# Splitting the first half of a GLU's weights, with its low parts between the first softmax steps

**Profile.** One profiled execution on the slowest core, in us unless ns is written; L12 is line 12 of the kernel. 1 busy time (PEld: TensorE's weight loads), 2 busy tenths in 40 slices (PEclk: granted clock), 3 DMA queues, 4 the chain that ended last, 5 costly groups with the idle time before them and its releaser, 6 DMA issues.

```text
span 1178.2 us, 20258 instructions
## 1 busy us (share of the span) xinstructions
PE 1172.0 (99%) x8494; PEld 1103.0 (94%) x8494; DVE 750.3 (64%) x759; ACT 426.0 (36%) x516; POOL 137.0 (12%) x83
## 2 busy tenths in 40 slices
PE   9999999999999999999999999999999999999998
PEld 7676576799999999999999999999999999999998
DVE  7899899889776565554455555446554545565454
ACT  6110022985444333333333433333433333433331
POOL 0511603000000001100000100000100000110000
PEclk9999999999999999999999999999999999999999
DMA  7543334424455444554554465455445545445553
GB/s 291 169 127 119 118 117 158 155 93 159 152 182 182 165 161 161 166 174 161 167 173 162 144 191 166 161 166 173 145 162 189 168 161 165 157 154 187 171 170 117
DMA packets 55192, 190.29 MB, mean 162 GB/s; under 512 B 7864, under 2 KB 10168, under 8 KB 54712
## 3 DMA queue, kind: packets, MB, share of 16 engines
q1 hardware_dynamic: 54824, 188.79, 48.3%
q10 hardware_dynamic: 288, 0.30, 0.1%
HBM read 185.82 MB, written 5.28 MB: 162 GB/s over the span
## 4 chain that ended last, share of the span: by engine, by line
PE 93%; DVE 4%; issue 1%; ACT 1%; DMA 1%; SPq 0%
PE psum L1380 93%; DVE states L747 1%; DVE turn L747 1%; DVE states L944 1%; DMA h_t<-in_x 1%; DVE out_turn L747 0%; DVE out_turn L986 0%; PE psum L1501 0%; ACT gate L608 0%; DVE q_t L1004 0%; ACT L517 0%; ACT L532 0%; DVE q_t L747 0%; ACT au L517 0%; ACT mov_b L544 0%
## 5 line engine op out<-in xcount | busy, mean ns | idle before, releaser
L738 DVE TENSOR_TENSOR w_lo<-w_raw,w_hi 128x1024 fp32r<-128x1024 f32 x292 | 407.1, 1406 | 385.4 <-ACT w_hi L451 384.6
L1380 PE MATMUL psum<-mov_b,w_hi 128*128 128x288 f32 x2624 | 522.4, 295 | 0.3 <-ACT gate L608 0.3
L451 ACT ACTIVATE w_hi<-w_raw 128x1024 fp32r<-128x1024 f32 x292 | 306.2, 1058 | 481.4 <-PE psum L1380 480.6
L1380 PEld LDWEIGHTS psum<-mov_b,w_hi 128*128 128x128 f32 x2624 | 419.8, 188 | 1.6 <-issue 0.7
L1380 PE MATMUL psum<-mov_a,w_hi 128*128 128x288 f32 x2048 | 406.6, 295 | 0.0
L1380 PE MATMUL psum<-mov_b,w_lo 128*128 128x288 f32 x1312 | 385.4, 294 | 0.0
L1380 PEld LDWEIGHTS psum<-mov_a,w_hi 128*128 128x128 f32 x2048 | 327.7, 188 | 0.1
L1380 PE MATMUL psum<-mov_a,w_lo 128*128 128x288 f32 x1024 | 300.7, 294 | 0.0
L1380 PEld LDWEIGHTS psum<-mov_b,w_lo 128*128 128x128 f32 x1312 | 247.6, 189 | 0.0
L1380 PEld LDWEIGHTS psum<-mov_a,w_lo 128*128 128x128 f32 x1024 | 193.3, 189 | 0.0
L1380 PE MATMUL psum<-x_g,w_raw 128*128 128x288 f32 x640 | 162.1, 410 | 0.4 <-ACT x_g L461 0.4
(11 more groups left out here) (182 smaller groups left out, 518.7 us busy)
## 6 DMA issues: line engine op xcount, KB each, us to landing
w_raw<-in_w SPq DMA_DIRECT2D x335, 512.0 KB, 3.3
h_t<-in_x SPq DMA_DIRECT2D x3, 576.0 KB, 9.1
out_y<-h_t SPq DMA_DIRECT2D x3, 576.0 KB
b_w<-in_b SPq DMA_DIRECT2D x1, 1024.0 KB, 7.6
c_w<-in_c SPq DMA_DIRECT2D x1, 1024.0 KB, 7.5
k_cache<-in_kc SPq DMA_DIRECT2D x1, 1024.0 KB, 5.5
v_cache<-in_vc SPq DMA_DIRECT2D x1, 1024.0 KB, 7.4
out_kc<-in_kc SPq DMA_DIRECT2D x1, 992.0 KB
```

Source lines behind the costliest of these rows:

```text
L451: nc.scalar.activation(hi3[:, n % SLOTS, :], raw3[:, n % SLOTS, :], ACT.Copy) \
L738: nc.vector.tensor_tensor(lo3[:, n % SLOTS, :], raw3[:, n % SLOTS, :], hi3[:, n % SLOTS, :].bitcast(F32), ALU.subtract) \
L1380: return nc.tensor.matmul(out, lhs_t, rhs, start=start, stop=stop)
```

**Starting point.**

- median of 3 runs: 1180.41 us (1180.36 to 1181.87)
- the profiled execution: 1179.99 us, span 1178.2 us
- TensorE matmul busy: 1172.0 us, 99% of the span
- VectorE busy: 750.3 us, 64%
- ScalarE busy: 426.0 us, 36%
- GpSimd busy: 137.0 us, 12%
- chain that ended last: TensorE 93%, VectorE 4%

**Task.**

```python
z = rmsnorm(x, p['attn_norm_g']) @ p['w_in']
q, k, v, u = split_projection(z)
attn = prompt_window_attention(q, k, v, slopes, sinks)     # and the sample form
y_ssm, h_re, h_im = ssm_mixer(u, h0_re, h0_im, A_bar, B_bar, ...)
g = jax.nn.gelu(y_ssm)
ssm_out = g * jax.nn.sigmoid(g @ p['w_glu'] + p['b_glu'])   # w_glu: 1024 x 1024
mix = jnp.concatenate([rmsnorm(attn, ...), rmsnorm(ssm_out, ...)], axis=-1)
h = x + mix @ p['w_out']
y = h + jnp.square(jax.nn.relu(rmsnorm(h, ...) @ p['w_mlp_up'])) @ p['w_mlp_down']
```

**Patch.** The first half of `w_glu` (steps 40 to 43) is split like the steps after it, so that glu0 runs through `gemm` with three fp32r products. Its high parts are copied on ScalarE, two after the first GELU and two after `u_his(1)`. On VectorE the low parts of steps 40 and 41 and `u_los(0)` come ahead of the first softmax; `u_los(1)` and step 42 follow the second, ahead of the scaling of the first probabilities, and step 43 follows that scaling. The tables change places in memory, so that those needed longest lie in the last two slots, and the counts of the semaphores follow.

```diff
+EARLY = tuple(range(S_GLU, S_SPLIT))
+
+def hi_count(n):
+    return n - S_SPLIT + 1 + len(EARLY) if n >= S_SPLIT else n - S_GLU + 1
+
+def lo_count(n):
+    return (n - S_SPLIT) // SLOTS + 1 + (n % SLOTS < len(EARLY)) if n >= S_SPLIT else 1
...
-        T_COS, T_SIN, T_RE, T_IM = range(4)
+        T_RE, T_IM, T_COS, T_SIN = range(4)
...
             def hi_part(n, past=0):
-                if n >= S_SPLIT + SLOTS:
+                if n - SLOTS in EARLY or n >= S_SPLIT + SLOTS:
                     act.wait_ge(step_used, past * BLOCK_STEPS + n - SLOTS + 1)
...
             gelu(0)
+            for n in EARLY[:2]:
+                hi_part(n)
...
             exps(0, 1)
             u_his(1)
+            for n in EARLY[2:]:
+                hi_part(n)
+            exps(1, 2)
             hi_part(S_SPLIT)
-            exps(1, 2)
             hi_part(S_SPLIT + 1)
             sample_exps(3)
             pt_out(0)
...
+            lo_part(EARLY[0])
+            u_los(0)
+            lo_part(EARLY[1])
             soft_max(0)
             q_norm(1, au3)
...
             soft_max(1)
+            u_los(1)
+            lo_part(EARLY[2])
             soft_scale(0, 1)
+            lo_part(EARLY[3])
             sample_max()
             soft_scale(1, 2)
-            u_los(0)
             sample_scale(3)
             lo_part(S_SPLIT)
             lo_part(S_SPLIT + 1)
...
             gate_mul(0)
             soft_max(2)
-            u_los(1)
             lo_part(S_SPLIT + 2)
...
             def glu(m, tiles):
-                if m == 0:
-                    gemm_full("glu0", S_GLU, HALF_STEPS, u3, tiles_ready(gelu_ready, per=4), tiles)
-                else:
-                    gemm(UNIT["glu1"], S_SPLIT, HALF_STEPS, b4, ready=tiles_ready(u_lo, per=4), part=tiles)
+                gemm(UNIT[f"glu{m}"], S_GLU + HALF_STEPS * m, HALF_STEPS, b4, ready=tiles_ready(u_lo, per=4), part=tiles)
```

More of the change, by code:

```diff
@@ L368, in load_step @@
                 if n >= S_SPLIT + SLOTS:
-                    sp.wait_ge(lo_split[n % SLOTS], (n - S_SPLIT) // SLOTS)
+                    sp.wait_ge(lo_split[n % SLOTS], lo_count(n - SLOTS))
                 elif n >= SLOTS:
@@ L428, in _ @@
                 for s in range(SLOTS):
-                    sp.wait_ge(lo_split[s], i + (S_MLP - S_SPLIT) // SLOTS)
+                    sp.wait_ge(lo_split[s], i + lo_count(S_MLP + s - SLOTS))
                     sp.dma_start(raw3[:, s, :],
@@ L735, in lo_part @@
             def lo_part(n, past=0):
-                dve.wait_ge(hi_split, past * BLOCK_STEPS + n - S_SPLIT + 1)
+                dve.wait_ge(hi_split, past * BLOCK_STEPS + hi_count(n))
                 nc.vector.tensor_tensor(lo3[:, n % SLOTS, :], raw3[:, n % SLOTS, :],
@@ L1389, in gemm @@
                     if kk == 0:
-                        pe.wait_ge(lo_split[n % SLOTS], past * (BLOCK_STEPS // SLOTS) + ((n - S_SPLIT) // SLOTS + 1))
+                        pe.wait_ge(lo_split[n % SLOTS], past * (BLOCK_STEPS // SLOTS) + lo_count(n))
                     if ready:
```

**Estimate beforehand.** TensorE was taken to bound this stretch. VectorE's added 6.0 us, less 3.0 of idle and 0.4 of a gap, made a lasting delay of 2.6 us; the forecast was 1183.2 us, range 1180.2 to 1186.2.

**Effect.** The edit hardly moved the run time (+0.25%).

| | before | after |
|---|---|---|
| median of 10 runs each, measured together | 1180.12 us (1179.87 to 1181.87) | 1183.22 us (1182.70 to 1184.34) |
| ratio | | 1.0025, 95% interval 1.0017 to 1.0033 |
| profiled execution, span | 1179.99 us, 1178.2 us | 1182.70 us, 1180.9 us |
| TensorE matmul busy | 1172.0 us | 1170.8 us |

The kernel is 3.1 us slower (1183.22 - 1180.12), although TensorE is busy for less time. The waits of TensorE after (columns: who waited, for whom, us in total, times, longest) have two entries that the kernel before lacks: 3.5 us for a low part, and 0.5 us for a PSUM bank that the second softmax reads.

What follows compares the result with a forecast made beforehand.

Steps and rivals of the forecast that it cites:

- Split chunks are shorter by about 0.9 us each (3.16 against 4.08), 3.3 us in all.: First GLU half on TensorE: chunks fall from 4.08 to 3.16 us, giving back about 3.3 us over four.
- VectorE's idle time of 3.0 us ahead of the first softmax holds two low parts and u's first one, but for 0.75 us.: VectorE before the first softmax: 3.7 us of work enters 3.03 us of idle, so that softmax starts about 0.75 us late.
- TensorE then waits about 4.3 us for the third step.: Third weight step: TensorE wants it near 218.2, VectorE finishes it at 222.6, so TensorE waits some 4.3 us.
- VectorE is 2.6 us late at the first low part of the second half, and that is the delay.: Start of second GLU half: 6.0 us added on VectorE, less 3.0 idle and 0.4 gap, leaves it 2.6 us late.
- A clock that fell after the wait would add about 2 us.: TensorE's clock after its new gap: a fall would add about 2 us; no earlier row showed so long a gap.
- The sample softmax is pushed back, and with it ScalarE's copy of the first turned probabilities.: Before the next scores: the fourth low part pushes the sample softmax, whose exponentials precede ScalarE's copy; no separate size given.
- If the third low part came in time, the whole gain of 3.3 us would stand, 1177.1 us.: Third weight step: with its low part ready before TensorE wants it, the full 3.3 us gain gives 1177.1 us.
- TensorE waits for nothing afterwards, so the delay lasts.: After the second GLU half starts: TensorE has no later waits to absorb the delay, so it stays to the end.

**Why the prediction held, and which of its steps missed.**

**The main cause.** The half is done in four chunks, one for each weight step, and splitting makes each of them shorter on TensorE. But VectorE and ScalarE, which prepare the split, had next to no free time behind the first softmax: before the change ScalarE worked there without a wait up to its copy of the first turned probabilities, and VectorE waited once, for 0.41 us. TensorE reached the third of the four weight steps at 218.6 us and waited 3.46 us for its low part, which VectorE started at 220.81, behind the second softmax and u's second low part. Just after this wait the granted clock fell to 0.50, and the third chunk took 4.84 us instead of 3.34. The sum along TensorE, from the trace: 3.46 of wait, 0.47 of a new wait for a PSUM bank, 1.50 of clock, less about 2.6 us from four chunks of 3.34 to 3.47 us in place of about 4.0, is +2.8 us; the second GLU half began 2.65 us later by its times in the traces, 2.84 counted from the start of the first chunk, and the whole took 3.1 us longer (1183.22 against 1180.12 us). With only the first two steps split, and none of the added work behind the first softmax, the kernel took 1179.51 us.

**Step by step.** The forecast of 1183.2 us was met by 1183.22. That it was this close is luck in part: a delay that was sized too large and a clock fall that the sum did not hold made up for each other.

- *Split chunks are shorter by about 0.9 us each (3.16 against 4.08), 3.3 us in all.* Right in kind, too large: the trace gives about 2.6 us in all. From one chunk's start to the start of the next work it is 3.37 against 4.08 us for the first. The Trainium skill, "FP8 and Floating Point Precision", TensorE Precision Notes, says that true FP32 takes four passes through the array; three products in place of four passes would make 4.08 us into 3.06, an estimate from that page. The trace agrees in direction; the measured ratio is 0.83.
- *VectorE's idle time of 3.0 us ahead of the first softmax holds two low parts and u's first one, but for 0.75 us.* Better than forecast: the three start at 205.10, 206.24 and 207.50 and the softmax at 208.64, only 0.25 us later than before (0.44 counted from the first chunk). The prediction's own terms, 3.7 less 3.03, make 0.7 and not 0.75, and operations that follow each other start 1.14 and 1.26 us apart, less than their records of 1.21 and 1.35 us.
- *TensorE then waits about 4.3 us for the third step.* The wait and its cause were right; it was 3.46 us, since VectorE came sooner and 0.47 us went into a wait that the prediction had not seen: the sample scores need the bank that the second softmax reads, and TensorE now comes there first.
- *VectorE is 2.6 us late at the first low part of the second half, and that is the delay.* This term was mis-sized: VectorE was 2.0 us late there (230.77 against 228.77), 2.2 counted from the first chunk. It also names the wrong gate. That low part took until about 232.0 us, and TensorE, which came at 233.34, last waited 0.26 us for ScalarE's gate. VectorE's delay reached TensorE by another way, through the third low part and through the sample softmax, ScalarE's copy and gate. With TensorE's wait filled by matmuls, so that its clock stayed up, the second half began 2.14 us late; without, 2.84, because of the clock.
- *A clock that fell after the wait would add about 2 us.* It fell, and belonged into the likeliest case. 1.50 us was its cost on the chunk. With TensorE's wait filled by 30 matmuls the clock stayed at 1.00 there and the kernel took 1182.44 us, so some 0.8 us of the end came from it; the rest was hidden behind VectorE and ScalarE, which were nearly as late. The Trainium skill, "TensorE: Matmul & The Clock Gate", Part 1, describes two levels of that clock, 1.2 and 2.4 GHz, with the lower one as what an idle engine gets and activity as what releases it. The trace agrees: 0.50 just after the wait, and 0.91 to 1.00 from about 226 us on.
- *The sample softmax is pushed back, and with it ScalarE's copy of the first turned probabilities.* Right: the copy began at 229.32 instead of 226.73, and ScalarE stood idle for 0.76 us ahead of the sample exponentials, until VectorE's sample maxima were there. What the prediction did not price are ScalarE's own two added high parts, 2.0 us in the same queue, a second limit close behind. With VectorE's added work taken out (the third and fourth low parts and u's second) the kernel still took 1181.62 us, 1.6 us less; the clock fell in that run as well, so this time is not ScalarE's alone.
- *If the third low part came in time, the whole gain of 3.3 us would stand, 1177.1 us.* No run met the condition, but the traces speak against the whole gain. The chunks themselves gave 2.6 us, and the wait for the bank took 0.47 of it. With nearly all added work of VectorE and ScalarE for the last two steps taken out, and matmuls in the wait to keep the clock up, the kernel took 1179.81 us; the low part then still came 1.2 us after TensorE could use it, as it stands behind the second softmax, and TensorE waited 0.77 us for ScalarE's copy. With two further high parts of ScalarE taken out, that second wait was gone and the time was 1179.20 us. Before the change ScalarE's copy had ended 0.7 us ahead of TensorE's third scores, so with ScalarE's queue as it was, little more than that could have come through; this is argued from the traces.
- *TensorE waits for nothing afterwards, so the delay lasts.* Right: behind 233.34 us the trace has no further TensorE wait, and the span of the profiled execution grew by 2.7 us (1178.2 to 1180.9).

What stays open: the intervals of the single runs (about 0.16% wide) overlap for neighbours such as 1183.22 and 1182.44 us, so the shares of VectorE, ScalarE and clock rest on the traces and on medians that agree with them. Whether another order of the same work on VectorE and ScalarE would win, with the third low part ahead of the second softmax for one, was not tried.

**What to carry to other kernels.**

When work moves off the limiting engine onto others, count the free time of every engine that takes it, stretch by stretch: here 3 us of VectorE's idle time held half of the change, and the other half cost more than it gave. Ask also which engine was second before the change and by how much: ScalarE's copy led TensorE by 0.7 us here, and once TensorE was faster it waited 0.77 us for that copy. And put a clock fall into the likeliest case when a change opens a gap of microseconds on a TensorE that had none: with the gap of 3.46 us all ten executions ran below a mean clock of 1.000.

**What the runs showed of the hardware.**

The granted clock fell to 0.50 after the wait of 3.46 us, and after a wait of 1.98 us too, in the run without VectorE's added low parts (third chunk 4.82 us); with 30 matmuls in the longer wait it stayed at 1.00 there. Without the added high parts as well, the wait was 1.24 us, and seven of twelve executions took about 1.4 us more than the other five, at a mean clock of 0.999; with nine matmuls of 224 columns in that wait none of eleven did. Where those seven lost their clock was not traced, and 11 of 56 executions of the kernel before, which has no such wait, were longer as well. One clock fall came without a wait: with the longer wait filled, the profiled execution fell to 0.50 between 262 and 264 us with TensorE busy throughout, behind matmuls of 16 and 128 columns for the sample output. Back-to-back VectorE operations of 1024 columns with records of 1.21 us started 1.14 us apart.
